# Two layers and a half in fp32 by split weights: output projection fills re-dealt, layer-norm squares summed on VectorE

**Trace summary.** How to read it: one execution, slowest core, us unless ns; L and a number is a source line. 1 busy time by engine, 2 the same in 40 slices (tenths; PEclk the granted TensorE clock), 3 DMA queues, 4 the chain that set the end, 5 groups by cost and what they waited for, 6 DMA issues and landing times.

```text
span 2079.1 us, 26062 instructions
## 1 busy us (share of the span) xinstructions
PE 2059.6 (99%) x10240; PEld 1721.1 (83%) x10240; DVE 1162.6 (56%) x1951; ACT 707.0 (34%) x1088; POOL 9.7 (0%) x23
## 2 busy tenths in 40 slices
PE   9999999999999999999999999999999999999998
PEld 8888888888889898898987888888887778888887
DVE  6647444432784766757658644441398875444323
ACT  4225322221523323334335422221334563222213
POOL 0000000000000000000000000000000000000000
PEclk9999999999999999999999999999999999999999
DMA  5862222232225142152322122222222122222221
GB/s 191 107 114 78 102 101 101 90 107 87 80 101 142 62 129 75 61 142 70 110 86 82 61 100 87 96 101 101 101 103 81 41 102 82 101 97 88 101 98 61
DMA packets 37194, 198.53 MB, mean 95 GB/s; under 512 B 3912, under 2 KB 7017, under 8 KB 15737
## 3 DMA queue, kind: packets, MB, share of 16 engines
q1 hardware_dynamic: 29008, 181.48, 25.0%
q10 hardware_dynamic: 7176, 13.23, 2.9%
q0 software_dynamic: 928, 2.70, 2.6%
HBM read 181.14 MB, written 3.67 MB: 89 GB/s over the span
## 4 chain that ended last, share of the span: by engine, by line
PE 94%; DVE 3%; ACT 2%; issue 1%; DMA 0%; DVEq 0%; POOL 0%; SPq 0%; ACTq 0%; POOLq 0%
PE bank L1684 80%; PE bank L1727 5%; PE bank L2015 2%; PE bank L1973 1%; PE bank L1991 1%; PE bank L1716 1%; DVE work L1007 1%; DVE w_lo L968 0%; ACT w_hi L555 0%; PE bank L2156 0%; PE bank L2032 0%; PE bank L2181 0%; DVE work L1072 0%; DVE h L1075 0%; PE bank L2257 0%
## 5 line engine op out<-in xcount | busy, mean ns | idle before, releaser
L1684 PE MATMUL bank<-x_hi,w_hi 128*128 128x512 f32 x1568 | 620.7, 396 | 0.0
L1684 PE MATMUL bank<-x_hi,w_lo 128*128 128x512 f32 x1568 | 611.1, 390 | 0.0
L1684 PE MATMUL bank<-x_lo,w_hi 128*128 128x512 f32 x1568 | 610.6, 389 | 0.0
L968 DVE TENSOR_TENSOR w_lo<-w_raw,w_hi 128x2048 fp32r<-128x2048 f32 (+1 forms) x143 | 300.9, 2111 | 423.2 <-ACT w_hi L555 423.1
L555 ACT ACTIVATE w_hi<-w_raw 128x2048 fp32r<-128x2048 f32 (+1 forms) x132 | 249.9, 1895 | 349.5 <-PE bank L1684 326.6
L1684 PEld LDWEIGHTS bank<-x_hi,w_hi 128*128 128x128 f32 x1568 | 294.5, 188 | 65.6 <-issue 5.8
L1684 PEld LDWEIGHTS bank<-x_hi,w_lo 128*128 128x128 f32 x1568 | 294.3, 188 | 62.6
L1684 PEld LDWEIGHTS bank<-x_lo,w_hi 128*128 128x128 f32 x1568 | 294.7, 188 | 59.7 <-issue 1.2
L1684 PE MATMUL bank<-ff_hi,w_hi 128*128 (+2 forms) x542 | 208.1, 384 | 0.0
L1684 PE MATMUL bank<-ff_lo,w_hi 128*128 (+2 forms) x542 | 207.9, 384 | 0.0
L1684 PE MATMUL bank<-ff_hi,w_lo 128*128 (+2 forms) x542 | 207.9, 384 | 0.0
(11 more groups left out here) (223 smaller groups left out, 2280.3 us busy)
## 6 DMA issues: line engine op xcount, KB each, us to landing
w_raw<-w_all SPq DMA_DIRECT2D x167, 1024.0 KB, 4.9
qk<-qk_next ACTq DMA_DIRECT2D x32, 384.0 KB, 10.7
w_raw<-w_all SPq DMA_DIRECT2D x6, 256.0 KB, 6.7
h<-x_t SPq DMA_DIRECT2D x3, 512.0 KB, 7.6
skew<-erow POOLq DMA_DIRECT2D x8, 192.0 KB, 8.7
out_t<-h SPq DMA_DIRECT2D x3, 512.0 KB, 3.0
bias<-skew POOLq DMA_DIRECT2D x8, 128.0 KB, 6.3
w_raw<-w_all SPq DMA_DIRECT2D x4, 128.0 KB, 3.8
```

The costliest lines, as they stand in the source:

```text
L968: ins = v.tensor_tensor(w_lo[p][:, part], raw, hi, ALU.subtract)
L1684: ins = mm(out, b if flip else a, a if flip else b, start=start and n == 0, stop=stop and n == 2, **kw)
```

**Timings so far.**

- median of the timed runs: 2080.47 us
- profiled execution, its own time: 2080.95 us
- its span: 2079.1 us
- busy: TensorE, VectorE, ScalarE: 99%, 56%, 34%
- mean granted TensorE clock: 0.996
- chain that ended last, TensorE's share: 94%
- start of one split matmul 128x512 to the next: 0.23 us at clock 1.00
- VectorE add of 128x512 (L1097), mean: 686 ns
- TensorE idle before L2015 at 1126.40 and at 1128.30, both ended by VectorE's `pt`: 0.30 us each
- first matmul into bank 6 after the steps, start: 1133.69 us

**Task.**

```python
def dilated_attention_mixer(x, positions, k_sh, v_sh, w_q, w_o):
    ...
    wts = jax.nn.softmax(jnp.stack(lses, axis=0), axis=0)
    o = jnp.einsum("gbsh,gbshd->bshd", wts, jnp.stack(outs, axis=0))
    return o.astype(x.dtype).reshape(B, S, N_HEADS * HEAD_DIM) @ w_o

def layer_norm(x, g, b):
    xf = x.astype(jnp.float32)
    mu = jnp.mean(xf, axis=-1, keepdims=True)
    var = jnp.mean(jnp.square(xf - mu), axis=-1, keepdims=True)
    y = (xf - mu) * lax.rsqrt(var + EPS)
    return (y * g.astype(jnp.float32) + b.astype(jnp.float32)).astype(x.dtype)

def conformer_conv(u, conv_dw, conv_dw_b, conv_ln_g, conv_ln_b, w_conv_pw):
    ...
    h = jax.nn.silu(layer_norm(h, conv_ln_g, conv_ln_b))
    return h @ w_conv_pw
```

**Patch.** Stage 0's sixteen fills move from steps 1 to 16 to steps 1 to 5, 7 to 16 and 19, in an order that ends with (6, 0), (7, 0), (6, 1), (7, 1). ScalarE rounds the third weight at step 15, VectorE takes its rest in two halves at steps 16 and 18; the fourth weight's rest is taken in quarters at steps 22, 23, 24 and 27. VectorE's additions to `part` skip step 25 and do two in step 26. Block 6 of the fourth weight goes into banks 0 and 1 in steps 28 and 29 and into the other six after the steps. In the norm, VectorE adds the four squared blocks and one matmul with ones sums them.

```diff
--- before.py
+++ after.py
@@ -215,16 +215,17 @@
                 yield "unit_end", done // chunks - 1, None
 
 
-FILL_A = 1
 FILL_B = 20
+LATE_QUARTERS = [22, 23, 24, 27]
+FIRST_FILLS = [(0, 0), (1, 0), (0, 1), (1, 1)] + [(m, half) for m in range(2, 6) for half in range(2)]
+FIRST_FILLS += [(6, 0), (7, 0), (6, 1), (7, 1)]
+FILL_STEPS = [1, 2, 3, 4, 5] + list(range(7, 17)) + [19]
 
 
 def fill_of(n):
 
-    if FILL_A <= n < FILL_A + 4:
-        return 0, (n - FILL_A) % 2, (n - FILL_A) // 2
-    if FILL_A <= n < FILL_A + 2 * KC:
-        return 0, (n - FILL_A) // 2, (n - FILL_A) % 2
+    if n in FILL_STEPS:
+        return (0,) + FIRST_FILLS[FILL_STEPS.index(n)]
     if FILL_B <= n < FILL_B + KC:
         return 1, n - FILL_B, 1
     return None
@@ -441,6 +442,7 @@
         ln_cent = sem("ln_cent")
         ln_sq = sem("ln_sq")
         ln_var = sem("ln_var")
+        ln_sqsum = sem("ln_sqsum")
         ln_r = sem("ln_r")
         ln_scaled = sem("ln_scaled")
         z_done = sem("z_done")
@@ -787,8 +789,8 @@
                     else:
                         act.wait_ge(unit_done, ATT_OUT + 2)
                     nc.scalar.activation(part[:, m, :], bank[2 + m % 2][:], ACT.Copy).then_inc(fill_saved, 1)
-                    if m == KC - 1:
-                        round_unit(ATT_OUT + 2)
+                elif n == 15:
+                    round_unit(ATT_OUT + 2)
                 elif n == FILL_B + 1:
                     round_unit(ATT_OUT + 3)
             mix_hi_block(7)
@@ -1454,21 +1456,27 @@
                         rest_parts(FFN_B, quarters(FFN_B)[(0, 1, 3)[n - 28]:last], last == 4)
                 if n == 0:
                     rest_unit(ATT_OUT + 1)
+                elif n == 16:
+                    dve.wait_ge(w_rounded, ATT_OUT + 3)
+                    rest_parts(ATT_OUT + 2, quarters(ATT_OUT + 2)[:2], False)
                 elif n == 18:
-                    rest_unit(ATT_OUT + 2)
+                    rest_parts(ATT_OUT + 2, quarters(ATT_OUT + 2)[2:], True)
                 elif n == 21:
                     mix_lo_block(6)
-                elif n == 23:
-                    rest_unit(ATT_OUT + 3)
-                fill = fill_of(n)
-                if fill and fill[0] == 1:
-                    m = fill[1]
-                    if m < KC - 1:
-                        dve.wait_ge(fill_done, KC + m)
-                    else:
-                        dve.wait_ge(unit_done, ATT_OUT + 3)
-                    dve.wait_ge(fill_saved, m + 1)
-                    v.tensor_tensor(part[:, m, :], part[:, m, :], bank[2 + m % 2][:], ALU.add).then_inc(fill_added, 1)
+                elif n in LATE_QUARTERS:
+                    q = LATE_QUARTERS.index(n)
+                    if q == 0:
+                        dve.wait_ge(w_rounded, ATT_OUT + 4)
+                    rest_parts(ATT_OUT + 3, quarters(ATT_OUT + 3)[q:q + 1], q == 3)
+                if FILL_B <= n < FILL_B + KC and n != 25:
+                    for m in (5, 6) if n == 26 else (n - FILL_B,):
+                        if m < KC - 1:
+                            dve.wait_ge(fill_done, KC + m)
+                        else:
+                            dve.wait_ge(unit_done, ATT_OUT + 3)
+                        dve.wait_ge(fill_saved, m + 1)
+                        v.tensor_tensor(part[:, m, :], part[:, m, :], bank[2 + m % 2][:],
+                                        ALU.add).then_inc(fill_added, 1)
             rest_parts(FFN_B + 1, quarters(FFN_B + 1)[2:3], False)
             mix_lo_block(7)
             rest_parts(FFN_B + 1, quarters(FFN_B + 1)[3:4], True)
@@ -1605,6 +1613,13 @@
             for b in range(CB):
                 v.scalar_tensor_tensor(c2[:, b, :], bank[0][:], -1.0 / C2, c2[:, b, :],
                                        ALU.mult, ALU.add).then_inc(ln_cent, 1)
+            total = ln_squares[:, 0:2, :].rearrange("p a n -> p (a n)")
+            for b in range(1, CB):
+                dve.wait_ge(ln_sq, b + 1)
+                if b > 1:
+                    dve.wait_ge(ln_sqsum, b - 1)
+                v.tensor_tensor(total, total, ln_squares[:, 2 * b:2 * b + 2, :].rearrange("p a n -> p (a n)"),
+                                ALU.add).then_inc(ln_sqsum, 1)
 
             rest_unit(PW2)
             dve.wait_ge(ln_r, 1)
@@ -2108,10 +2123,14 @@
                         ins.then_inc(unit_done, 1)
                     elif half:
                         ins.then_inc(fill_done, 1)
-            pe.wait_ge(w_split, ATT_OUT + 4)
-            pe.wait_ge(mix_ready, 2 * KC - 1)
-            pe.wait_ge(at_negmax, 16 * KC)
-            for m in range(KC):
+                if n == 28:
+                    pe.wait_ge(w_split, ATT_OUT + 4)
+                    pe.wait_ge(mix_ready, 2 * KC - 1)
+                    pe.wait_ge(at_negmax, 16 * KC)
+                if 28 <= n < 30:
+                    m = n - 28
+                    products(bank[m][:], weights(ATT_OUT + 3, m * P), mix_hi[:, 6, :], mix_lo[:, 6, :], True, False)
+            for m in range(2, KC):
                 if m == 2:
                     pe.wait_ge(fill_added, KC)
                 elif m == 4:
@@ -2233,11 +2252,9 @@
             for m in (6, 7):
                 attention_rows(1, m, m - 4, False).then_inc(part_done, 1)
             attention_rows(1, 0, OUT2_BANK[0], False)
-            for b in range(CB):
-                pe.wait_ge(ln_sq, b + 1)
-                ins = mm(bank[1][:], ones[:], ln_squares[:, 2 * b:2 * b + 2, :].rearrange("p a n -> p (a n)"),
-                         start=b == 0, stop=b == CB - 1)
-            ins.then_inc(ln_var, 1)
+            pe.wait_ge(ln_sqsum, CB - 1)
+            mm(bank[1][:], ones[:], ln_squares[:, 0:2, :].rearrange("p a n -> p (a n)"), start=True,
+               stop=True).then_inc(ln_var, 1)
             for m in range(1, 4):
                 ins = attention_rows(1, m, OUT2_BANK[m], False)
             ins.then_inc(unit_done, 1)
```

**Effect.** Change in run time: -0.19%.

The changed kernel took 2076.06 us, the median of ten runs (2074.05 to 2078.24), against 2080.56 us for the kernel before in the same comparison (ten runs, 2078.59 to 2082.90): ratio 0.9981, 95% interval 0.9973 to 0.9990, 4.5 us less. The forecast was 2075.9 us. The profiled execution took 2075.46 us, with a span of 2073.7 us, 5.4 us less than before.

What follows compares the result with a forecast made beforehand. TensorE, busy 99% of the span, was taken as the bound. Terms of -1.6 (norm), -1.9 (gaps), -1.6 (clock), -0.4 (step 25) and +0.6 (end) gave -4.9 us, taken as -4.6: 2075.9 us, range 2073.0 to 2079.0.

Steps and rivals of the forecast that it cites:

- small new waits: Nowhere placed in the kernel: an allowance that took the summed saving from 4.9 to 4.6 us.
- The gaps at MAXPERM and at the first fill of the third weight: In the attention, TensorE's idle 1.55 and 0.67 us are closed by the moved fill and the halved rest: 1.9 us saved.
- The clock: In the attention, TensorE's clock, halved for 1103 to 1105 behind the gaps, likely stays full: 1.6 us saved.
- The gap at step 25: In the attention, a 0.67 us wait at 1117.10 behind a whole unit's rest; quarters give about 0.4 us back.
- The end of the group: In the attention, two moved products push V3 back 0.8 us; TensorE waits 1.3 us more for OUT: 0.6 us lost.
- The norm: Three of four matmuls with ones go, 2.3 us; TensorE waits 0.7 us for VectorE's additions: net 1.6 us saved.
- The strongest other way: Low clock behind new waits at OUT and in the norm, 1.6 us each, and MAXPERM delayed: 2080.0 us, no change.

**Why the prediction was right, and where a step was mis-sized.**

Forecast: 2075.9 us, 4.6 us less than before. Measured: 2076.06, 4.5 us less. The main cause is that TensorE, which holds 94% of the chain that ended last, has no idle gap left before MAXPERM (32 small matmuls, part of the merge of the branches) of the second pair of heads, and so keeps its full clock behind it. With the sixteen fills (products of the output projection) put back into steps 1 to 16, and nothing else undone, the kernel took 2079.06 us: 3.0 of the 4.5 us are gone, with a gap of 1.82 us and a mean granted clock of 0.72 for the 5 us around and behind it. The second cause is the norm, 1.56 us. The total came out closer than its terms: two of them were off by 0.9 us each, in opposite directions, and that they cancelled was luck. The forecast had also taken 0.3 us off its sum of 4.9 for small new waits, without a row for it; by the rows the five terms measured 4.51 together.

**The gaps at MAXPERM and at the first fill of the third weight, forecast -1.9 us: right.** The starts of MAXPERM and of that fill moved by 0.96 and 0.73 us, together 1.69. One fill of 1.4 us stands where TensorE had stood still for 1.55 us, and half of the third weight's rest is taken at 1095.62, in time in which VectorE had waited for scores. With only the fills put back, the second gap stayed closed (1.68 us from MAXPERM to that fill, against 1.69 in the changed kernel and 2.42 before) and the first came back: each is closed by its own edit.

**The clock, forecast -1.6 us: right, and shown in the traces.** The profile before has 0.50 for 1103 to 1105, the level of 1.2 GHz, behind 1.55 and 0.67 us of standing still with light matmuls between them; the profile after has 1.00, 2.4 GHz, and the stretch is 1.51 us shorter. That it is the standing still which matters was shown with six matmuls that nobody reads in the reopened gap: MAXPERM didn't move, and the clock behind it was 1.00, and the first product into bank 6, which waits for the group's last result, came 1.56 us sooner, measured from the group's first MAXPERM. The clock was low behind this MAXPERM in all three profiled kernels with a gap of 1.55 to 1.82 us before it, and at 1.00 in all five without. The first gap is enough: with the norm's part alone on the kernel before, the clock fell ahead of the second. The timed runs fit (2078.07 us with the six matmuls, 2079.06 without), but that difference isn't clear of their spread. The Trainium skill, "TensorE: Matmul & The Clock Gate", section "What's actually happening", says that the clock is set by how busy TensorE has been, and takes one of two values, half or full. The trace agrees: matmuls of 512 columns came every 0.43 us at 0.50 and every 0.23 us at 1.00, and the low level came behind idle time.

**The gap at step 25, forecast -0.4 us: too small, by 0.9.** The forecast expected part of a 0.67 us wait for transposed values back, once the fourth weight's rest is taken in quarters. Up to FACTORPERM, the 8 small matmuls behind that wait, 0.92 us were gained, and up to V1, the first of the last three products with the values, another 0.38, 1.3 in all. The wait went away whole, and not in part, and smaller pauses behind it went with it. How much of this is the quarters' and how much is the moved additions' was not tried, so the cause of this term stays open between the two.

**The end of the group, forecast +0.6 us: the step that failed, by its size and by what set it.** The forecast said that two products moved ahead of V3, the last product with the values, push it back by 0.8 us and leave the wait for the last OUT (VectorE's writing of the attention's output `o_t`, which frees banks 6 and 7) uncovered, some 1.3 us. V3 came only 0.37 us later (4.05 us behind V1 against 3.68): the two products of 0.69 us took the place of some 1.0 us of unused time (1.38 less 0.37), not of the 0.6 us of idle time that the rows showed ahead of V2 and V3. The wait was 2.76 us and the loss 1.55. What was overlooked is a chain over three engines: the fourth weight's last quarter, now in step 27, is what frees the raw buffer; the next weight for that buffer landed at 1125.1, 5.0 us after the quarter's end (before, 5.1 us after the end of the whole rest); and ScalarE has to round it for 1.92 us before it gets to the logarithms that OUT needs. With the quarter in step 25 the wait was 1.35 us and the stretch from the group's first MAXPERM to bank 6 1.09 us shorter (2075.40 us); with the two products back behind the steps and the quarter left late, bank 6 was written no sooner (67.23 us behind the group's first MAXPERM against 67.04) and the kernel took 2076.41 us. Neither of these two medians is clear of the spread of the runs; the distances are from the traces. The forecast's own mechanism, the products that push V3, was thus not what set OUT in the changed kernel. With the quarter in step 25, where OUT stood behind VectorE's rests and no longer behind the late weight, the loss from V1 to bank 6 was 0.14 us (9.21 against 9.07) and V1 came 0.32 us later. The forecast was 0.95 us too kind here and 0.9 us too hard at step 25; that the two cancelled was luck.

**The norm, forecast -1.6 us: right.** Three of four matmuls with ones went; they had taken 0.76 us each. VectorE's last addition ends after TensorE gets there, which then waits 0.64 us (forecast 0.7), and the first product behind the norm comes 1.56 us sooner: 0.91 us are lost ahead of the sum and 2.47 gained from its start on. Alone on the kernel before, this part gave 1.75 us (2079.04 against 2080.79); put back in the changed kernel it cost 0.8 us by the medians (2076.88), while all eight traces show 1.56: from the mean's second pair of matmuls to that product it is 13.76 us with the old sum and 12.20 or 12.21 with the new one. The Trainium skill, "FP8 and Floating Point Precision", section "TensorE Precision Notes", says that true fp32 takes four passes through the array; the trace agrees roughly: the four matmuls of 512 columns took 0.90 us each by their 3.60 us of busy time and 0.76 us by their starts, 3.9 and 3.3 times the 0.23 us from one matmul of a split product to the next.

**Not foreseen:** 0.97 us of the profiled executions' 5.4 us came from a stretch that the change doesn't touch, at 1635 to 1645, in which the profiled execution of the kernel before ran at 0.78 and 0.88 of the clock and that of the changed one at 1.00. The timed difference of 4.5 us is as large as the two intended parts, 2.95 and 1.56, together; its interval (ratio 0.9973 to 0.9990, 2.1 to 5.6 us) is too wide to show that no third part is in it. The strongest other way, a low clock behind the new waits that eats the gain, didn't come true in the changed kernel's profile, where the clock stayed at 1.00 even behind 2.76 us of waiting. It did come in the profiles of two of its variants, at 1130 to 1135.

**What to carry to other kernels.**

Where one engine is busy 99% of the time, look for its few long gaps with light work around them: independent work moved into such a gap can give back its own length and as much again in clock (here 1.2 and 1.4 us). Before a piece of a buffer's last reading is moved later, follow what waits for that buffer: here the last read, a quarter of 0.68 us in step 27 where the whole rest had stood in step 23, came 3.95 us later (from the group's first MAXPERM), put off a 1 MB load by 3.86 us and, through ScalarE, whose program has the rounding first, a result that had no part in it. Compare profiles by distances from a common mark, and look at the clock of untouched stretches before a difference of a microsecond is given to the change.

**What the runs showed of the hardware.**

The same wait doesn't always bring the low clock. Behind the wait of 1.61 us for `mix_lo` in the second block, the clock fell in the profile of the kernel before and in that of the changed kernel with the old norm (0.82 and 0.84 for 1630 to 1640), and stayed at 1.00 in the other six. Around the wait for OUT it fell where that was 1.86 us (0.82 for 1130 to 1135) and where it was 2.64 us (0.66), and not where it was 1.35, 2.73, 2.76 or 2.77 us. A fall in attention cost 1.4 to 1.6 us on TensorE; that in the second block cost 1.6 us in the kernel before, and 0.65 us of it came back in a shorter wait. Behind the gap before MAXPERM it fell in three profiles of three. The changed kernel's ten runs show the same: the three with a mean clock of 0.997 have a median of 2076.95 us, the five with 0.998 one of 2075.81 us, the one with 0.999 took 2074.05 us and the one with 0.996 took 2078.24 us. What decides between the two is open; no run here was made for it.

A low clock can also hide a bound of another engine: with it gone, TensorE waited 0.49 us for VectorE's convolution taps, where before it had come after them. The six profiles without the low clock have this wait, 0.45 to 0.49 us, and the two with it have none.
